# In the mixer's schedule, the DeltaNet step stands in front of the attention step it is paired with

## The diff under test

The DeltaNet step, with the steps without matmuls that follow it, is put into the list directly in front of the attention step of the same slot, for all engines at once. In slots where no attention step was waiting, nothing changes: a DeltaNet step in every second slot, at the slot's end. Which DeltaNet step goes with which attention step stays as it was.

```diff
+    def dn_step():
+        if dn[0][0] == "rest":
+            dn.pop(0)
+        else:
+            items.append(("dn",) + dn.pop(0))
+        while dn and dn[0][0] in OFF_PE:
+            items.append(("dn",) + dn.pop(0))
+
     for n, (kind, t, _) in enumerate(jobs):
         for k in range(KT):
             beside = bool(ready)
-            placed = False
             items.append(("mm", n, k))
...
             if slot >= free_slot and ready:
+                if n > 1 + 3 * NH and dn:
+                    dn_step()
                 items.append(ready.pop(0))
-                placed = True
                 free_slot = slot + GAP[items[-1][0]]
...
             items += combine.pop(slot, [])
-            if n > 1 + 3 * NH and dn and (placed if beside else k % 2 == 1):
-                if dn[0][0] == "rest":
-                    dn.pop(0)
-                else:
-                    items.append(("dn",) + dn.pop(0))
-                while dn and dn[0][0] in OFF_PE:
-                    items.append(("dn",) + dn.pop(0))
+            if n > 1 + 3 * NH and dn and not beside and k % 2 == 1:
+                dn_step()
         items.append(("evac", n))
```

## The program it belongs to

```python
def hybrid_mixer(xn, w_in, ...):
    proj = xn @ w_in                       # one projection feeds both branches
    ...
    for gi, (window, dilation) in enumerate(ATTN_GROUPS):      # 3 groups, 4 heads of 64
        o_g, lse_g = dilated_window_attention(aq[:, :, gi], ak[:, :, gi], av[:, :, gi], window, dilation)
    ...
    # attention, per block of 128 queries: s = q k^T + mask; m = max(s); p = exp(s - m); o = p v
    o_b = gated_delta_rule_chunked(dq, dk, dv, g, beta)
    # DeltaNet, per chunk: decay, (I + M)^-1 by blocks, v_new = u - w S, o = q S + qk v_new, S = S gl + k^T v_new
    y = jax.nn.sigmoid(gate_a) * (o_a @ w_pa) + jax.nn.sigmoid(gate_b) * (o_b @ w_pb)
    return y @ w_o
# then a gated convolutional feed-forward layer and a final RMSNorm
```

## Baseline

| what | value |
|---|---|
| median time, three runs | 1639.51 us |
| profiled execution: its own time / its span | 1641.98 us / 1640.3 us |
| TensorE busy, whole span | 1596.2 us (97%) |
| VectorE / ScalarE / GpSimd busy | 882.6 / 578.5 / 648.6 us (54% / 35% / 40%) |
| TensorE busy from 400 to 500, 500 to 600, 600 to 700 us | 99.90, 100.00, 99.94 us |
| VectorE busy in the same three stretches | 47.52, 49.63, 46.00 us |
| mean of one VectorE operation: mask L1347, two key tiles / maximum L1350 / one step result out of PSUM (L1324, L1312) | 1.058 / 0.931 / 0.681, 0.683 us |

### Profiler output for the unedited kernel

One profiled execution on the slowest core, in us unless ns is written; L12 is line 12 of the kernel. 1 busy time (PEld: TensorE's weight loads), 2 busy tenths in 40 slices (PEclk: granted clock), 3 DMA queues, 4 the chain that ended last, 5 costly groups with the idle time before them and its releaser, 6 DMA issues.

```text
span 1640.3 us, 20502 instructions
## 1 busy us (share of the span) xinstructions
PE 1596.2 (97%) x7955; PEld 1328.8 (81%) x7955; DVE 882.6 (54%) x1326; ACT 578.5 (35%) x838; POOL 648.6 (40%) x477
## 2 busy tenths in 40 slices
PE   7999999999999999999999998999999999889998
PEld 4888888888888888887888886888888888678886
DVE  5322223454536353567453248566665566678876
ACT  4422222123232234323222234444444444344445
POOL 3334332213132222224324357878888877000011
PEclk9999999999999999999999999999999999999999
DMA  5232432121213042444466022222333332696685
GB/s 170 70 97 79 122 89 60 42 72 34 69 38 86 20 125 76 129 109 140 141 209 224 37 93 71 90 91 92 111 112 116 104 103 78 206 336 207 196 265 183
DMA packets 202764, 192.24 MB, mean 117 GB/s; under 512 B 23236, under 2 KB 156844, under 8 KB 202668
## 3 DMA queue, kind: packets, MB, share of 16 engines
q1 hardware_dynamic: 202448, 190.85, 37.4%
q10 hardware_dynamic: 220, 0.09, 0.0%
HBM read 142.57 MB, written 48.33 MB: 116 GB/s over the span
## 4 chain that ended last, share of the span: by engine, by line
PE 91%; DVE 5%; DMA 2%; issue 1%; SPq 1%; ACT 0%; POOL 0%; DVEq 0%
PE acc L561 37%; PE acc L2449 12%; PE bank_ab L1407 7%; PE bank_ab L2449 6%; PE acc L2459 6%; PE att_ps L2449 5%; PE att_ps L2459 3%; PE bank_ab L2459 3%; PE acc L1842 3%; PE att_ps L1482 2%; PE bank_ab L1842 1%; PE att_ps L1842 1%; DMA f_raw<-in_w_down_dram 1%; PE att_ps L1464 1%; DVE u_t_full L1798 1%
## 5 line engine op out<-in xcount | busy, mean ns | idle before, releaser
L561 PE MATMUL acc<-xh,w_high 128*128 128x512 f32 x832 | 276.8, 409 | 0.6 <-POOL xl L1731 0.6
L561 PE MATMUL acc<-xl,w_high 128*128 128x512 f32 x832 | 262.2, 392 | 0.0
L561 PE MATMUL acc<-xh,w_low 128*128 128x512 f32 x832 | 261.1, 390 | 0.0
L972 POOL TENSOR_TENSOR w_low<-w_raw,w_high 128x1024 fp32r<-128x1024 f32 x49 | 117.4, 2396 | 347.3 <-ACT w_high L1054 347.3
L561 PEld LDWEIGHTS acc<-xh,w_low 128*128 128x128 f32 x832 | 156.5, 188 | 34.2
L561 PEld LDWEIGHTS acc<-xl,w_high 128*128 128x128 f32 x832 | 156.6, 188 | 33.9
L561 PEld LDWEIGHTS acc<-xh,w_high 128*128 128x128 f32 x832 | 147.1, 189 | 27.0 <-issue 3.8
L1145 ACT ACTIVATE sc<-sc,mx 128x128 f32<-128x128 f32 (+1 forms) x96 | 35.5, 440 | 173.5 <-DVE mx L1351 173.5
L1245 DVE SCALAR_TENSOR_TENSOR cs<-acc,prm,cs 128x1023 f32<-128x1023 f32 (+2 forms) x36 | 46.1, 1281 | 77.0 <-ACT cs L1072 76.1
L2236 POOL TENSOR_TENSOR f_h<-f_h,f_fw 128x512 f32<-128x512 f32 x8 | 11.0, 1369 | 184.8 <-ACT f_junk L2159 184.8
L2459 PE MATMUL acc<-f_w_high,f_gh 128*128 128x512 f32 x176 | 69.9, 397 | 12.2 <-DVE f_gl L2321 12.1
(11 more groups left out here) (386 smaller groups left out, 3831.6 us busy)
## 6 DMA issues: line engine op xcount, KB each, us to landing
w_raw<-in_w_in_dram SPq DMA_DIRECT2D x51, 512.0 KB, 4.5
f_raw<-glu_d SPq DMA_DIRECT2D x66, 256.0 KB, 3.0
f_raw<-in_w_down_dram SPq DMA_DIRECT2D x55, 256.0 KB, 3.8
w_raw<-in_w_up_dram SPq DMA_DIRECT2D x24, 512.0 KB, 5.1
glu_d<-u_free_high SPq DMA_DIRECT2D x22, 512.0 KB, 4.7
u_raw_even<-in_w_up_dram SPq DMA_DIRECT2D x20, 512.0 KB, 4.6
f_raw<-gsum_d SPq DMA_DIRECT2D x33, 256.0 KB, 3.3
conv_d<-so SPq DMA_DIRECT2D x16, 512.0 KB, 3.0
```

The costliest lines, as they stand in the source:

```text
L561: mm = nc.tensor.matmul(out[:, lo:hi], w, xx[:, lo:hi], start=first and j == 0, stop=last and j == 2)
L972: g.tensor_tensor(wl[:, n % 2], raw[:, n % 2], wh[:, n % 2].bitcast(F32), ALU.subtract).then_inc(s_wlo, 1)
```

## Measured

Run time went up by 1.9%.

The changed kernel takes 1671.22 us (median of five runs, 1668.90 to 1673.32); the kernel before, beside it, 1639.51 us. The ratio is 1.0193, with a 95% interval of 1.0179 to 1.0207: 31.7 us slower. The profiled execution after is the fastest of its five (1668.9 us, span 1667.2 us), and that of before lies above its median (1641.98 us, span 1640.3 us), so the two traces differ by 26.9 us.

A forecast was written before the change was run, and what follows sets the result against it. TensorE was taken to set the pace, busy practically throughout; waits of 13 us at kkD, 13.5 at kS and 3 at the rest, about 29 us, all on its path, gave 1668 us, range 1654 to 1683 us.

The forecast's parts named there:

- the three slots of projection: Between a_qk and a_pT in a kkD unit: slots of some 1.4 us cover a 4.4 us chain; TensorE waits 3.3 or 2.2 us.
- The pairing: Fifteen DeltaNet steps a chunk, three a unit: a_qk's go with kkD, T5, kS, so, P4 in turn, about five each in 24 units.
- 13 us on `kkD`: Five kkD units, two with two key tiles: VectorE sits until GpSimd made the decay; TensorE waits about 3.3 or 2.2 us each.
- 3 us on the other steps: Units with T5, so or P4 in front of the scores' mask: 0 to 0.6 us each, 3 us together.
- the term for `kS`: Five kS units: kS and sv2 hold VectorE some 5 us, TensorE waits 3.4 or 2.2 us each, 13.5 us together.

## Looking back

### Why the prediction was right, and where its sum was not

**The main cause.** The slowdown of 31.7 us (1639.51 to 1671.22 us, ratio 1.0193) is made on VectorE, by two of the DeltaNet's steps that now stand in front of the mask of the scores: `kkD`, whose product on VectorE needs the decay that GpSimd makes, and `kS`, five operations on VectorE with three of the solver (`sv2`) behind them. Only VectorE's order has to be put right for these two steps, with all else as changed, and the kernel takes 1643.13 us, ratio 1.0032: five sixths of the loss are gone (0.0161 of 0.0193). `kkD` alone behind its attention step on VectorE gives 1654.16 us (ratio 1.0094), `kS` alone 1662.44 us (ratio 1.0137).

**How it works.** The prediction said that VectorE must finish the DeltaNet step before it takes up the mask, and that the chain from scores to exponentials then outlasts the three slots of projection that cover it. The trace shows just this. Before, the mask began right behind the scores, 0.13 us after TensorE had turned to the next step, and the exponentials were done some 1.4 us before the transposes that read them. After, in a unit with `kkD`, VectorE stands idle until GpSimd has made the decay (until 410.95 us), multiplies (0.69 us), and begins the mask at 411.65 us, 2.75 us behind the scores; TensorE then waits 2.99 us for the exponentials. In a unit with `kS` VectorE is busy instead, and the mask begins 2.91 us behind the scores. The Trainium skill ("PSUM — Partial Sum Buffer", "Engine vs sequencer instructions") says that the queues of ScalarE, VectorE and GpSimd are strictly first in, first out; the trace agrees, with VectorE idle from 408.90 to 411.04 us in front of `kkD`'s product while the mask could have run.

**The pairing.** It was read from the schedule that fifteen steps a chunk against three steps a unit lock the pairs, so that `kkD` and `kS` meet the scores five times each in 24 units. The waits of the trace are at these ten units (19.8 of 20.8 us), and at no unit with `T5`, `so` or `P4`.

**The sum.** The prediction put 13 us on `kkD`, 13.5 us on `kS` and 3 us on the other steps, 29 us, and forecast 1668 us. `kkD` measured 11.8 us, since its waits were 2.99 us with two key tiles and 1.93 with one, where 3.3 and 2.2 were expected. The step that failed is the term for `kS`: it measured 8.0 us. VectorE was taken to be held for some 5 us by `kS` and `sv2`; it was held for 3.64 us, since the four operations of 0.344 us overlap (four in 1.13 us), the three of `sv2` last 2.09 us rather than 2.6, and the sum of the single times, 4.6 us, was rounded up. Taken off the expected waits of 3.4 and 2.2 us, these 1.36 us leave 2.0 and 0.8 us, and the waits for the exponentials were 1.94 us with two tiles and 0.68 to 0.86 with one; the fifth wait, 3.75 us, came at the transposes of v. In a unit with `kS` TensorE also has the next DeltaNet step's matmuls (1.05 us) to run in front of the transposes, where a unit with `kkD` has none, so that `kS` costs less though the mask comes about as late. The 3 us for the other steps measured nothing. What the sum left out is the clock, 6.7 us, and 2.8 us of the mixer's 30.3 whose cause stays open. So the total came out near partly by luck: some 8 us too much on waits stand against these two.

**The clock.** After four of the waits the matmuls run slower for some microseconds, at a granted clock of 0.71 to 0.75 over windows of about 6 us, and of 0.50 from 417 to 419 us alone; pairs of projection matmuls that start 0.46 us apart elsewhere then start 0.85 us apart, close to half the rate. The Trainium skill ("TensorE: Matmul & The Clock Gate", "What's actually happening") gives two levels, 1.2 and 2.4 GHz; the trace agrees, by that 0.50 and by those 0.85 and 0.46 us. With the whole VectorE in the old order, where no wait was over 1.4 us between 300 and 700 us, the clock read 1.00 throughout that stretch. No run held the clock while the waits stayed, so its 6.7 us are read from the windows and not shown by a change of their own.

**What it is not.** That TensorE's new order of matmuls makes the loss by itself is refuted: with that order kept and `kkD` and `kS` put back on VectorE, a ratio of 1.0032 is left, some 5 us, of which 2.9 us are waits in its trace. TensorE's order itself can then hardly cost more than the rest of these 5 us. Putting whole engines back did not bring the old time either: with all of VectorE in the old order (1656.65 us, ratio 1.0112) the wait for the exponentials fell from 16.0 to 0.6 us, but some 12 us of waits for the DeltaNet's own results came in its place, and with TensorE alone in the old order the kernel took 1727.34 us (ratio 1.0548), because TensorE and VectorE then went through different lists.

**What stays open.** With `kkD` and `kS` behind for all engines the ratio is still 1.0045; 4.7 us of its trace are two waits for the copy of the last unit's output, each held up by a solver's product that ran 1.8 to 1.9 us longer than its like while a GpSimd product ran, and 1.6 us are the lower clock behind the first. That this copy put in front, or GpSimd's work moved, would give the old time was not tried. The 2.8 us of the changed kernel's mixer that neither its waits nor the clock hold were not followed up.

### What to carry to other kernels

Where several streams of work share one list, the order on a lightly used engine (VectorE is busy less than half the time here) can cost more than the order on the one that sets the pace: put in front what the pacing engine will ask for first, and behind it whatever must itself wait for a third engine. Before a step is moved, compare for each pairing how long the step holds the shared engine with the time left on the waiting chain, and count what the pacing engine has to do meanwhile; here the ten pairings that put the mask 2.6 to 3.2 us behind the scores brought 19.8 of the 20.8 us of new waits, and the other fourteen, with 0.05 to 1.4 us, none. An order that is changed on one engine alone makes new waits where two lists disagree.

### What the runs showed of the hardware that was not expected

A wait of TensorE costs more than its length when the clock falls behind it: 6.7 us on top of 20.8 us of waits here. It didn't follow the length alone: after a wait of 1.93 us at 333 us the clock read 0.75, after equal waits at 506 and 667 us the windows read 1.00. So the 1.7 us that each low stretch cost can't be added to every wait.

A VectorE product can run far longer while GpSimd works. With `kkD` and `kS` behind for all engines a small one (32 partitions x 72 elements) took 2.11 us, from 588.03 to 590.14 us, while a GpSimd product ran from 587.55 to 590.01 us; another of the same shape took 0.28 us. In the same trace one of 32 x 512 took 2.88 us beside a GpSimd product, against 0.99 without. The Trainium skill ("SBUF — State Buffer", "SBUF: two separate sides") says that the two engines share a pair of ports, which goes for the whole instruction to whichever starts first of a GpSimd instruction and a VectorE one with two inputs in SBUF, as this has, the latter only against a GpSimd one that reads SBUF; the end of the stretched product 0.13 us behind GpSimd's agrees, though no run here moved GpSimd's work away to show it.
